# Streaming conv encoder layer on eight cores: a split of fp32 matmuls into two forms, changed to three fp16 matmuls, with more units split

## The chip, the cores and the metric

The kernel runs on all 8 cores of one Trainium2 chip, as one program with one launch. Each core computes its own frames and reads all weights itself. The metric is the device time in microseconds (us) of the slowest core; the median of 3 runs of the kernel before is 245.15 us (244.35 to 247.29).

## The reference

One layer of a streaming encoder and a final norm, all in fp32, for 1024 prompt frames and 64 frames of a running stream, D = 1024 channels:

```
h = rmsnorm(x);  z = h @ w_in                      # 1024 x 4608
mixer A: u = a * sigmoid(a_gate); causal depthwise conv of 31 taps; LayerNorm; swish; @ w_a_out (512 x 1024)
mixer B: b * conv3(c * v);                                                            @ w_b_out (512 x 1024)
x = x + (sigmoid(gA) * yA + sigmoid(gB) * yB) @ w_o          # 1024 x 1024
h = rmsnorm(x); g, v = h @ w_up (1024 x 5632); g = conv3(g)
x = x + (silu(g) * v) @ w_down (2816 x 1024);  y = rmsnorm(x)
```

The last rows of the inputs of the three convolutions are outputs too (the new states).

## The kernel before, in words

**Tiling.** Channels lie on the 128 partitions and frames along the row: 138 columns per core in most of the program, 140 where a conv of 3 taps needs history, 168 where the one of 31 taps does. A *unit* is the product of one output tile of 128 channels: 8 matmuls for an input of 1024 channels, 4 for 512, 22 for 2816. The units run in one order on TensorE: `AG AV` x4 (mixer A's gate and value), `BC BV BG` x4 (mixer B), `GB` x8, `YB` x8, `GA` x8, `YA` x8 (merge gates and the mixers' outputs), `WO` x8, `FG FV` x22 (a feature tile of the FFN: gate and value; "feature f" below), `DN` x8. Unit n writes PSUM bank n mod 6, so that it waits until unit n - 6 has been read out (`evacuated`).

**Weights.** 59 chunks of 16 tiles (1 MB) pass through a ring of 8 slots (`w_ring`). SyncE issues each transfer when TensorE, or the split, has left the slot.

**Split.** A *whole* unit multiplies fp32 weights as they come (line 529; each fp32 matmul is two records in the trace). In a *split* unit ScalarE writes the rounded weight `w_hi` (line 751, one piece of 8 tiles, 128x1024) and VectorE the rest `w_lo` in fp16 (line 1038, in halves of 128x512). TensorE then runs per tile one matmul of `w_hi` with the rounded input and its rest side by side (276 columns, line 546) and one of `w_lo` with the input in fp16 (138 columns, line 556). The two results lie beside each other in one bank and are added afterwards: ScalarE copies one out (line 757), VectorE adds the other. Split are `GA` 0 to 3, `WO`, `FV` 4 to 21, eight of the `FG`, and `DN`.

**Order.** Every engine's queue is written out by hand; semaphores connect them. VectorE has, in this order: mixer A's gates; the taps of the 31-tap conv for channel tiles 0 to 2 (93 instructions, line 984), with mixer B's bodies between; splits; the merge; the LayerNorm; per feature a gate, a value, a `COPY_PREDICATED` of history, three conv taps (lines 1193 and 1197), and pieces of the split for a feature 3 later. ScalarE rounds and does the activations; GpSimd (POOL) adds the conv's fourth channel tile, and per feature multiplies `f_act` and rounds it. Before `GA` 0, `GA` 2 and `GA` 4 TensorE waits for the LayerNorm's mean, variance and root on VectorE.

Of the kernel before, what the change touches and what calls it, by code (L numbers as in the profile page):

```python
# [21 lines left out]
F32 = mybir.dt.float32  # L22
# [53 lines left out]
def unit_tiles():  # L76
# [11 lines left out]
    for f in range(KF):  # L88
# [22 lines left out]
SCALE = 256.0  # L111

SPLIT_MERGE = 4
SPLIT_FROM = 4
SPLIT_GATES = range(SPLIT_FROM + 1, KF - 2, 2)
SPLIT_UNITS = sorted([GA(m) for m in range(SPLIT_MERGE)] + [WO(m) for m in range(KD)] +
                     [FV(f) for f in range(SPLIT_FROM, KF)] + [FG(f) for f in SPLIT_GATES] +
                     [DN(m) for m in range(KD)])

REST_UNITS = [n for n in SPLIT_UNITS if n not in [FG(f) for f in SPLIT_GATES]]

PIECE = CHUNK // 2
PIECE_RING = 7
# [7 lines left out]
LEAD = 3  # L132

EARLY_PIECES = 2

SPLIT_H2_AT = 1
# [7 lines left out]
def last_piece(m):  # L144
# [3 lines left out]

WO_FIRST = PIECE_OF[FIRST_TILE[WO(0)]]
WO_ROUNDED_BESIDE = [[], [], [0], [1], [], [2], [3, 4], [5]]
WO_SPLIT_AFTER = [[6], [7], [], [], [], [], [], []]
# [3 lines left out]

FFN_PIECES = [[PIECE_OF[FIRST_TILE[n]] for n in (FG(f), FV(f)) if n in SPLIT_UNITS] for f in range(KF)]
DOWN_FIRST = PIECE_OF[FIRST_TILE[DN(0)]]
SPLIT_EARLY = [q for pieces in FFN_PIECES for q in pieces][:EARLY_PIECES]  # L160
SPLIT_BESIDE = [[q for q in (FFN_PIECES[f + LEAD] if f + LEAD < KF else [DOWN_FIRST + f + LEAD - KF])
                 if q not in SPLIT_EARLY] for f in range(KF)]
SPLIT_LAST = list(range(SPLIT_BESIDE[-1][-1] + 1, last_piece(1) + 1))
SPLIT_AFTER = [range(last_piece(m + 1) + 1, last_piece(m + 2) + 1) if m + 2 < KD else [] for m in range(KD)]
# [11 lines left out]
X_PARTS = [(0, 2), (2, 4), (4, 6), (6, 8)]  # L176
X_PART_OF = [i for i, (a, b) in enumerate(X_PARTS) for _ in range(a, b)]
W_FIRST = CHUNK // 4
# [11 lines left out]
TAPS_FIRST, TAPS_BETWEEN = 9, 18  # L190
# [3 lines left out]
PRODUCTS = 4  # L194
# [6 lines left out]
def build_program():  # L201
    nc = bass.Bass("TRN2", target_bir_lowering=False)
    x_t = nc.dram_tensor("x_t", [P, KD, W_ALL], F32, kind="ExternalInput").ap()
    weights = nc.dram_tensor("weights", [CHUNKS, P, CHUNK * P], F32, kind="ExternalInput").ap()
    params = nc.dram_tensor("params", [P, N_PARAMS], F32, kind="ExternalInput").ap()
    norm1 = nc.dram_tensor("norm1", [P, KD], F32, kind="ExternalInput").ap()
# [6 lines left out]
    with ExitStack() as ctx:  # L213
# [7 lines left out]
        w_hi = sbuf("w_hi", [P, PIECE_RING, PIECE * P], F32R)  # L221
        w_lo = sbuf("w_lo", [P, PIECE_RING, PIECE * P], F16)
        x = sbuf("x", [P, KD, W_ALL])
        g1 = sbuf("g1", [P, KD])
# [76 lines left out]
        f_conv_acc = [sums[:, 0, s * W_OUT:(s + 1) * W_OUT] for s in range(2)]  # L301
# [52 lines left out]
        def bank_rest(n, width):  # L354

            return banks[:, n % BANKS, width:2 * width]

        def rest_there(n):

            return rest_out, REST_UNITS.index(n) + 1  # L360

# [5 lines left out]
        def evacuated(n):  # L367

            return bank_free[n % BANKS], n // BANKS + 1
# [8 lines left out]
        EARLY = 9 * (KA - CONV_DVE)  # L378

        TAPS_POOL = [(k, c) for k in range(TAPS_A) for c in range(CONV_DVE, KA)]  # L380

        with nc.Block() as block:
            @block.sync
            def _(sp):
                first = W_FIRST * P
                for i, (a, b) in enumerate(X_PARTS):
                    sp.dma_start(x[:, a:b, :], x_t[:, a:b, :]).then_inc(x_in[i], 16)
                    if i < 2:
                        sp.dma_start(w_ring[:, 0, i * first:(i + 1) * first],
                                     weights[0, :, i * first:(i + 1) * first]).then_inc(w_first[i], 16)  # L390
                sp.dma_start(w_ring[:, 0, 2 * first:], weights[0, :, 2 * first:]).then_inc(w_in[0], 16)
                for c in range(1, CHUNKS):
# [6 lines left out]
                    sp.dma_start(w_ring[:, c % RING, :], weights[c]).then_inc(w_in[c % RING], 16)  # L399
# [8 lines left out]
                sp.wait_ge(f_state_done, KF)  # L408
# [7 lines left out]
            def _(pool):  # L416
# [44 lines left out]
                def act_to_16(f):  # L461
                    pool.wait_ge(act_done, f + 1)
                    pool.tensor_copy(act_16[:, f, :], f_act[:, f % 2, :]).then_inc(act_16_done, 1)

                def rest_of_act(f):
# [5 lines left out]
                for f in range(KF):  # L471
# [5 lines left out]
                    if f >= 2:  # L477
                        rest_of_act(f - 2)
# [845 lines left out]
```

## Time and profile before

| | |
|---|---|
| median of 3 runs | 245.15 us |
| profiled execution, its own time | 244.67 us |
| span of its slowest core (1 of 8; 240.3 to 243.1) | 243.1 us |
| mean granted TensorE clock of that core | 0.958 |
| busy: PE, DVE, ACT, POOL | 223.6, 190.4, 129.4, 84.8 us |
| `w_lo` on DVE, 120 halves | 84.8 us, 746 ns each |
| `w_hi` on ACT, 60 pieces | 60.8 us, 1045 ns each |
| DMA | 64.06 MB, 264 GB/s over the span |

PE is TensorE, DVE VectorE, ACT ScalarE, POOL GpSimd. A duration is longer than the distance between two starts, since the next instruction begins before the last has ended; where engines are full, the distance of the starts is what counts. A busy PE may still be at half clock.

### The profile page before, as it was taken

The page shows a single profiled execution, that of the slowest core. Times are in us where ns is not written, and L with a number is a line of the kernel's source. Part 1 is how long each engine was busy: PE and PEld are TensorE (multiplying, and loading weights), DVE is VectorE, ACT ScalarE, POOL GpSimd, SP SyncE. Part 2 cuts the span into 40 slices and gives each one's busy share as a digit, 9 for nine tenths or more (in the row PEclk, how much of TensorE's full clock was granted, in tenths as well). Part 3 has the DMA queues.
Part 4 walks back from the last instruction along what each step waited for, and adds up shares of the span by engine and source line. Part 5 has one row for each costly group of instructions (what it writes and reads, how often), then busy time and mean ns, then how long its engine had stood idle before and what let it go on. Part 6 is the DMA issues. An engine that isn't in the chain of part 4 may idle for free.

```text
span 243.1 us, 6825 instructions; the slowest of 8 cores (240.3 to 243.1 us)
## 1 busy us (share of the span) xinstructions
PE 223.6 (92%) x1924; PEld 216.9 (89%) x1924; DVE 190.4 (78%) x557; ACT 129.4 (53%) x324; POOL 84.8 (35%) x188
## 2 busy tenths in 40 slices
PE   6499999999995999999999999999999979999870
PEld 5299999999995999999999999999999968999860
DVE  1222689999999649888678999999999978984944
ACT  3100113568470149756647766567774669793830
POOL 2001601775300010000046776677666770121231
PEclk9659999999999799999999999999999997999997
DMA  5999999999999498899978999999999996991002
GB/s 102 226 327 325 342 332 330 341 321 336 325 340 329 181 274 266 311 276 283 307 278 280 295 313 325 341 325 332 305 328 309 298 326 258 242 15 3 4 0 93
DMA packets 12516, 64.06 MB, mean 264 GB/s; under 512 B 3648, under 2 KB 4416, under 8 KB 5056
## 3 DMA queue, kind: packets, MB, share of 16 engines
q1 hardware_dynamic: 12192, 63.49, 85.9%
q8 instruction: 16, 0.26, 0.6%
q14 instruction: 20, 0.16, 0.4%
q10 hardware_dynamic: 288, 0.15, 0.2%
HBM read 62.89 MB, written 0.74 MB: 262 GB/s over the span
## 4 chain that ended last, share of the span: by engine, by line
PE 52%; DVE 20%; issue 15%; ACT 4%; DMA 4%; another core or an unknown queue 2%; DVEq 1%; SPq 1%; ACTq 0%; POOL 0%; POOLq 0%
PE banks L529 24%; PE banks L546 18%; PE banks L556 8%; DVE sums L984 6%; DVE w_lo L1038 4%; DMA x<-x_t 4%; ACT w_hi L751 2%; DVE conv_b L991 2%; DVE sums L1197 1%; DVE sums L1193 1%; DVE gate_rs L954 1%; DVE conv_b L988 1%; ACT gate_sig L710 1%; DVE merged L1254 1%
## 5 line engine op out<-in xcount | busy, mean ns | idle before, releaser
L1038 DVE SCALAR_TENSOR_TENSOR w_lo<-w_ring,w_hi 128x512 f16<-128x512 f32 x120 | 84.8, 746 | 3.0 <-ACT w_hi L751 2.7
L751 ACT ACTIVATE w_hi<-w_ring 128x1024 fp32r<-128x1024 f32 x60 | 60.8, 1045 | 1.4 <-DMA w_ring<-weights 1.4
L546 PE MATMUL banks<-h_parts,w_hi 128*128 128x276 f32 (+1 forms) x304 | 49.0, 302 | 0.0
L529 PE MATMUL banks<-h_norm,w_ring 128*128 128x138 f32 (+1 forms) x384 | 45.7, 282 | 0.0
L529 PEld LDWEIGHTS banks<-h_norm,w_ring 128*128 128x128 f32 x384 | 45.5, 190 | 0.0
L546 PEld LDWEIGHTS banks<-h_parts,w_hi 128*128 128x128 f32 x304 | 41.0, 189 | 0.3
L434 POOL TENSOR_TENSOR root_col<-mean_col,minus_half 128x2 f32<-128x2 f32 x3 | 2.1, 704 | 75.5 <-DVE mean_col L912 75.5
L546 PE MATMUL banks<-act_parts,w_hi 128*128 128x276 f32 x176 | 26.6, 306 | 1.8 <-DVE act_parts L1222 0.9
L529 PE MATMUL banks<-h_raw,w_ring 128*128 128x168 f32 x128 | 23.2, 345 | 4.5 <-DVE h_raw L934 3.2
L546 PEld LDWEIGHTS banks<-act_parts,w_hi 128*128 128x128 f32 x176 | 24.5, 200 | 2.6 <-issue 2.3
L529 PEld LDWEIGHTS banks<-h_raw,w_ring 128*128 128x128 f32 x128 | 21.6, 217 | 5.7 <-issue 5.7
L556 PE MATMUL banks<-h,w_lo 128*128 128x138 f16 (+1 forms) x304 | 25.6, 224 | 0.0
L984 DVE SCALAR_TENSOR_TENSOR sums<-u,par,sums 128x148 f32<-128x148 f32 x87 | 24.8, 371 | 0.0
L529 PE MATMUL banks<-squares,w_ring 128*128 128x140 f32 x160 | 21.1, 285 | 0.0
L871 ACT ACTIVATE f_silu<-f_conv 128x138 f32<-128x138 f32 x22 | 7.0, 319 | 25.8 <-DVE f_conv L1197 25.8
L556 PEld LDWEIGHTS banks<-h,w_lo 128*128 128x128 f16 x304 | 18.3, 97 | 2.6
L475 POOL COPY f_state<-f_gate 128x2 f32<-128x2 f32 x44 | 13.5, 338 | 18.0 <-DVE f_gate L1179 18.0
L529 PEld LDWEIGHTS banks<-squares,w_ring 128*128 128x128 f32 x160 | 19.7, 190 | 0.0
L486 POOL TENSOR_TENSOR f_act<-gated_a,f_silu 128x138 f32<-128x138 f32 x21 | 19.0, 905 | 0.0
L452 POOL TENSOR_TENSOR conv_a<-conv_a,tap_product 128x148 f32<-128x148 f32 x30 | 15.0, 499 | 8.0 <-ACT tap_product L719 4.2
L757 ACT ACTIVATE f_value_rest<-banks 128x138 f32<-128x138 f32 x38 | 10.3, 271 | 10.7 <-PE banks L556 6.8
L529 PE MATMUL banks<-h,w_ring 128*128 128x140 f32 (+1 forms) x128 | 15.7, 282 | 0.0
(127 smaller groups left out, 293.2 us busy)
## 6 DMA issues: line engine op xcount, KB each, us to landing
w_ring<-weights SPq DMA_DIRECT2D x58, 1024.0 KB, 11.4
x<-x_t SPq DMA_DIRECT2D x4, 168.0 KB, 7.0
w_ring<-weights SPq DMA_DIRECT2D x2, 256.0 KB, 6.2
w_ring<-weights SPq DMA_DIRECT2D x1, 512.0 KB, 9.6
par<-params SPq DMA_DIRECT2D x1, 295.0 KB, 10.6
y_t<-merged SPq DMA_DIRECT2D x1, 276.0 KB
y_t<-merged SPq DMA_DIRECT2D x1, 138.0 KB
y_t<-merged ACTq DMA_DIRECT2D x1, 138.0 KB
```

The costliest lines, as they stand in the source:

```text
L452: pool.tensor_tensor(conv_a[:, c, :], conv_a[:, c, :], product, ALU.add).then_inc(tap_pool, 1)
L475: kept = pool.tensor_copy(f_state[:, f, seg * HF:(seg + 1) * HF], f_gate[:, f % 2, at:at + HF])
L486: pool.tensor_tensor(f_act[:, (f - 1) % 2, :], f_value[:, (f - 1) % 2, :], f_silu[:, (f - 1) % 2, :], ALU.mult).then_inc(act_done, 1)
L529: last = pe.matmul(bank(n, width), w_ring[:, chunk % RING, at * P:(at + 1) * P], rhs(k), start=k == 0, stop=k == UNIT_K[n] - 1)
L546: last = pe.matmul(bank(n, 2 * width), w_hi[:, q % PIECE_RING, at * P:(at + 1) * P], parts(k), start=k == 0, stop=apart and k == UNIT_K[n] ...
L556: last = pe.matmul(bank(n + 1, width) if apart else bank_rest(n, width), w_lo[:, q % PIECE_RING, at * P:(at + 1) * P], low(k), start=apart ...
L751: act.activation(w_hi[:, q % PIECE_RING, :], raw_piece(q), ACT.Copy, scale=SCALE).then_inc(w_hi_done, 1)
L757: act.activation(dst, bank_rest(n, W_OUT), ACT.Copy, scale=scale).then_inc(rest_out, 1)
L871: act.activation(f_silu[:, f % 2, :], f_conv[:, f % 2, :], ACT.Silu).then_inc(silu_done, 1)
L984: dve.scalar_tensor_tensor(out, src, w, so_far, ALU.mult, ALU.add).then_inc(tap_a, 1)
L991: dve.scalar_tensor_tensor(out, shifted(k), weight(k), out, ALU.mult, ALU.add).then_inc(tap, 1)
L1038: split = dve.scalar_tensor_tensor(w_lo[:, q % PIECE_RING, cols], raw_piece(q)[:, cols], SCALE, w_hi[:, q % PIECE_RING, cols].bitcast(F32) ...
```

## The change

`w_hi` and both parts of the input become fp16, scaled so that the rests stay in range. A split unit is now three fp16 matmuls per tile into the same columns of one bank: `w_hi` x hi, `w_hi` x lo, then `w_lo` x hi. There are no separate results to add: the copies of line 757 and the additions go, and the scale is taken off where the bank is read. For mixer B, units `BC BV BG` 0 and 1 are split and those of 2 and 3 stay whole; all eight `GA`, and `FG` and `FV` 4 to 21, `WO` and `DN` are split (58 units of 8 tiles and 8 of 22, in place of 38 and 8). The `w_hi`/`w_lo` rings hold 14 pieces, not 7. VectorE writes a `w_lo` piece in one instruction of 128x1024. ScalarE takes the first of the three FFN taps; VectorE multiplies the value directly with the gate for features 4 on, and POOL keeps one subtraction per feature. The taps of the 31-tap conv stay on VectorE for three of four channel tiles; two of them now stand between the steps of mixer B's conv. At the start x comes in two transfers (with the norm's weights in front), and the first chunk in four.

```diff
-SPLIT_MERGE = 4
+SPLIT_B = 2
+SPLIT_MERGE = 8
 SPLIT_FROM = 4
-SPLIT_GATES = range(SPLIT_FROM + 1, KF - 2, 2)
+WHOLE_GATES = ()
-PIECE_RING = 7
+PIECE_RING = 14
-LEAD = 3
+LEAD = 4
-TAPS_FIRST, TAPS_BETWEEN = 9, 18
+TAPS_FIRST, TAPS_BETWEEN, TAPS_BESIDE_YB = 4, 2, 9
...
+                sp.dma_start(g1_and_x[:, 0:X_CUT], x_first).then_inc(x_in[0], 16)
+                sp.dma_start(w_ring[:, 0, 0:quarter], w_quarters[0]).then_inc(w_first[0], 16)
+                sp.dma_start(g1_and_x[:, X_CUT:], x_second).then_inc(x_in[1], 16)
+                for i in range(1, QUARTERS):
+                    sp.dma_start(w_ring[:, 0, i * quarter:(i + 1) * quarter], w_quarters[i]).then_inc(w_first[i], 16)
...
-                        last = pe.matmul(bank(n, 2 * width), w_hi[:, q % PIECE_RING, at * P:(at + 1) * P], parts(k),
-                                         start=k == 0, stop=apart and k == UNIT_K[n] - 1)
+                        pe.matmul(bank(n, width), rounded, hi(k), start=k == 0, stop=False)
+                        if need_lo:
+                            need_lo(k)
+                        pe.matmul(bank(n, width), rounded, lo(k), start=False, stop=False)
...
+                        last = pe.matmul(bank(n, width), w_lo[:, q % PIECE_RING, at * P:(at + 1) * P], hi(k),
+                                         start=False, stop=k == UNIT_K[n] - 1)
...
+                def lower_weights(q):
+                    dve.wait_ge(w_hi_done, q + 1)
+                    dve.scalar_tensor_tensor(w_lo[:, q % PIECE_RING, :], raw_piece(q), W_SCALE,
+                                             w_hi[:, q % PIECE_RING, :], ALU.mult, ALU.subtract).then_inc(w_lo_done, 1)
...
+                        dve.scalar_tensor_tensor(f_act[:, f % 2, :], bank(FV(f), W_OUT), ACT_SCALE * unscale(FV(f)),
+                                                 f_silu[:, f % 2, :], ALU.mult, ALU.mult).then_inc(act_done, 1)
```

How the queues move is shown by the order of instructions. VectorE from mixer A's third gate to the first taps; before:

```order
L967 COPY_PREDICATED u<-own,par 128x30
L951 TENSOR_TENSOR gate_in<-banks,rs 128x168
L954 TENSOR_TENSOR gate_rs<-gate_sig,rs 128x168
L958 TENSOR_TENSOR u<-banks,gate_rs 128x104
L960 TENSOR_TENSOR u<-banks,gate_rs 128x64
L964 COPY u<-u 128x30
L965 COPY_PREDICATED u<-own,par 128x30
L967 COPY_PREDICATED u<-own,par 128x30
L980 TENSOR_SCALAR sums<-u,par 128x148 x3
```

and in the change:

```order
L933 SCALAR_TENSOR_TENSOR h_lo<-h_norm,h_hi 128x140 x4
L891 SCALAR_TENSOR_TENSOR w_lo<-w_ring,w_hi 128x1024 x2
L912 TENSOR_TENSOR gate_in<-banks,rs 128x168
L915 TENSOR_TENSOR gate_rs<-gate_sig,rs 128x168
L919 TENSOR_TENSOR u<-banks,gate_rs 128x104
L921 TENSOR_TENSOR u<-banks,gate_rs 128x64
L925 COPY u<-u 128x30
L926 COPY_PREDICATED u<-own,par 128x30
L928 COPY_PREDICATED u<-own,par 128x30
L891 SCALAR_TENSOR_TENSOR w_lo<-w_ring,w_hi 128x1024 x4
L959 TENSOR_SCALAR sums<-u,par 128x148 x3
```

The rest of h (four more stand after the second gate) and six pieces of mixer B's weights now come ahead of the first tap.

VectorE from the last merge of `YB` to the root of the variance; before:

```order
L1055 TENSOR_TENSOR merged<-banks,gates_b 128x138 x7
L1069 TENSOR_TENSOR centred<-conv_a,sums 128x138 x4
L929 TENSOR_TENSOR total<-squares 128x138
L929 TENSOR_TENSOR total<-total,squares 128x138 x2
L1061 TENSOR_TENSOR gates_a<-banks,f_value_rest 128x138
L904 TENSOR_TENSOR picked<-sums,ident 128x138
```

and in the change:

```order
L886 TENSOR_TENSOR total<-total,conv_a 128x138 x2
L891 SCALAR_TENSOR_TENSOR w_lo<-w_ring,w_hi 128x1024
L1013 TENSOR_TENSOR merged<-banks,gates_b 128x138
L891 SCALAR_TENSOR_TENSOR w_lo<-w_ring,w_hi 128x1024
L1013 TENSOR_TENSOR merged<-banks,gates_b 128x138
L891 SCALAR_TENSOR_TENSOR w_lo<-w_ring,w_hi 128x1024
L1013 TENSOR_TENSOR merged<-banks,gates_b 128x138
L1026 TENSOR_TENSOR centred<-conv_a,sums 128x138 x4
L891 SCALAR_TENSOR_TENSOR w_lo<-w_ring,w_hi 128x1024
L886 TENSOR_TENSOR total<-squares 128x138
L886 TENSOR_TENSOR total<-total,squares 128x138 x2
L891 SCALAR_TENSOR_TENSOR w_lo<-w_ring,w_hi 128x1024
```

Pieces of `GA`'s weights now stand between the sum for the mean (`total<-total,conv_a`) and the one for the variance (`total<-total,squares`), and one between that and the root.

VectorE in the FFN, two features before (the second row is the value of the feature in front):

```order
L1174 TENSOR_TENSOR f_gate<-banks,f_gate_rest 128x140
L1155 SCALAR_TENSOR_TENSOR gated_a<-banks,f_value_rest 128x138
L1179 COPY_PREDICATED f_gate<-own,par 128x2x2
L1038 SCALAR_TENSOR_TENSOR w_lo<-w_ring,w_hi 128x512
L1193 TENSOR_SCALAR sums<-f_gate,par 128x138
L1038 SCALAR_TENSOR_TENSOR w_lo<-w_ring,w_hi 128x512
L1197 SCALAR_TENSOR_TENSOR sums<-f_gate,par,sums 128x138
L1197 SCALAR_TENSOR_TENSOR f_conv<-f_gate,par,sums 128x138
L1155 SCALAR_TENSOR_TENSOR gated_a<-banks,f_value_rest 128x138
```

and one feature in the change:

```order
L1120 COPY_PREDICATED f_gate<-own,par 128x2x2
L891 SCALAR_TENSOR_TENSOR w_lo<-w_ring,w_hi 128x1024
L1108 SCALAR_TENSOR_TENSOR f_act<-banks,f_silu 128x138
L1129 SCALAR_TENSOR_TENSOR sums<-f_gate,par,sums 128x138
L891 SCALAR_TENSOR_TENSOR w_lo<-w_ring,w_hi 128x1024
L1134 SCALAR_TENSOR_TENSOR f_conv<-f_gate,par,sums 128x138
```

Before, an odd feature splits one piece and an even one two; now every feature from 4 on has two, and one tap less.

## Rows read from the trace of the kernel before

**Rows 1.** Busy time by stretch: us, PE, PEld, DVE, ACT, POOL, clock, DMA share, GB/s

```profile
137.00:178.00 41.00, 41.00 (x398) 39.76 (x397) 40.06 (x101) 26.90 (x64) 28.32 (x60) 1.00 0.99 320
201.70:206.20 4.50, 4.50 (x24) 4.43 (x25) 3.52 (x7) 4.49 (x9) 0.43 (x1) 0.62 0.58 213
```

**Rows 2.** Chain of waits, FFN and DN on PE: start, us, what

```profile
147.89 1.96 PE banks L529 x16
149.85 1.03 PE banks L546 x8
150.88 0.50 PE banks L556 x8
...
207.61 2.85 PE banks L546 x22
210.46 1.37 PE banks L556 x22
```

**Rows 3.** Timeline of DVE, one feature of the FFN: start, us, instruction

```profile
145.94 0.29 DVE L1155 SCALAR_TENSOR_TENSOR gated_a<-banks,f_value_rest 128x138 f32<-128x138 f32 x1
...
146.22 0.68 DVE L1038 SCALAR_TENSOR_TENSOR w_lo<-w_ring,w_hi 128x512 f16<-128x512 f32 x1
146.82 0.36 DVE L1193 TENSOR_SCALAR sums<-f_gate,par 128x138 f32<-128x138 f32 x1
147.09 0.97 DVE L1038 SCALAR_TENSOR_TENSOR w_lo<-w_ring,w_hi 128x512 f16<-128x512 f32 x1
...
148.25 1.40 DVE L1038 SCALAR_TENSOR_TENSOR w_lo<-w_ring,w_hi 128x512 f16<-128x512 f32 x2
```

**Rows 4.** Timeline of DVE, splits while POOL is idle

```profile
95.61 3.69 DVE L1038 SCALAR_TENSOR_TENSOR w_lo<-w_ring,w_hi 128x512 f16<-128x512 f32 x6
```

**Rows 5.** Timeline of POOL, the FFN and the start of it

```profile
147.03 0.48 POOL L467 TENSOR_TENSOR act_parts<-f_act,act_parts 128x138 fp32r<-128x138 f32 x1
147.47 0.92 POOL L486 TENSOR_TENSOR f_act<-gated_a,f_silu 128x138 f32<-128x138 f32 x1
...
125.75 4.42 POOL L459 TENSOR_TENSOR squares<-h,rs 128x140 f32<-128x140 f32 x8 [1.94 <-ACT rs L698]
```

**Rows 6.** Timeline of ACT in the FFN

```profile
143.64 1.99 ACT L751 ACTIVATE w_hi<-w_ring 128x1024 fp32r<-128x1024 f32 x2
```

**Rows 7.** Timeline of DVE, mixers: first taps, taps alone, rest of h

```profile
34.16 1.10 DVE L980 TENSOR_SCALAR sums<-u,par 128x148 f32<-128x148 f32 x3
...
39.39 5.11 DVE L984 SCALAR_TENSOR_TENSOR sums<-u,par,sums 128x148 f32<-128x148 f32 x18
...
72.25 1.78 DVE L1029 SCALAR_TENSOR_TENSOR h_parts<-h_norm,h_parts 128x138 fp32r<-128x138 f32 x8
```

**Rows 8.** Timeline of PE: start, YB 6 and 7, FG 0, DN 1

```profile
11.97 6.72 PE L529 MATMUL banks<-h_raw,w_ring 128*128 128x168 f32 x24 [2.43 <-DVE h_raw L934]
...
79.21 3.78 PE L529 MATMUL banks<-q_b,w_ring 128*128 128x138 f32 x16 [2.79 <-DVE merged L1055]
...
118.22 3.29 PE L529 MATMUL banks<-h,w_ring 128*128 128x140 f32 x26
...
201.69 4.55 PE L546 MATMUL banks<-act_parts,w_hi 128*128 128x276 f32 x22
```

**Rows 9.** Timeline of DVE: LayerNorm (centred, root), the YA loop (two merges)

```profile
83.38 0.91 DVE L1069 TENSOR_TENSOR centred<-conv_a,sums 128x138 f32<-128x138 f32 x4
...
86.81 0.30 DVE L904 TENSOR_TENSOR picked<-sums,ident 128x138 f32<-128x138 f32 x1 [0.97 <-PE sums L565]
...
89.00 0.23 DVE L916 TENSOR_SCALAR root_diag<-ident,root_col 128x10 f32<-128x10 f32 x1
...
103.00 0.30 DVE L1117 TENSOR_TENSOR merged<-merged,gated_a 128x138 f32<-128x138 f32 x1
...
103.94 0.30 DVE L1117 TENSOR_TENSOR merged<-merged,gated_a 128x138 f32<-128x138 f32 x1
```

**Rows 10.** The page: what the DMA engines moved, 40 slices of 6.08 us

```profile
GB/s 102 226 327 325 342 332 330 341 321 336 325 340 329 181 274 266 311 276 283 307 278 280 295 313 325 341 325 332 305 328 309 298 326 258 242 15 3 4 0 93
```

More of the change, by code:

```diff
@@ L163 @@
-SPLIT_LAST = list(range(SPLIT_BESIDE[-1][-1] + 1, last_piece(1) + 1))
-SPLIT_AFTER = [range(last_piece(m + 1) + 1, last_piece(m + 2) + 1) if m + 2 < KD else [] for m in range(KD)]
+GA_FIRST, WO_FIRST = len(B_UNITS), len(B_UNITS) + len(GA_UNITS)
+F_FIRST = WO_FIRST + KD
+DN_FIRST = F_FIRST + len(F_UNITS)
+SPREAD_PIECES = lambda first, counts: [list(range(first + sum(counts[:i]), first + sum(counts[:i + 1])))
+                                       for i in range(len(counts))]
+B_BEFORE_LAST_GATE = min(2, len(B_UNITS))
@@ L173 @@
     N_PARAMS += _count
-X_PARTS = [(0, 2), (2, 4), (4, 6), (6, 8)]
-X_PART_OF = [i for i, (a, b) in enumerate(X_PARTS) for _ in range(a, b)]
-W_FIRST = CHUNK // 4
+X_HALF = KD // 2
+X_CUT = KD + X_HALF * W_ALL
+QUARTERS = 4
+W_FIRST = CHUNK // QUARTERS
 WARM_UP = 9
@@ L384, in _ @@
             def _(sp):
[L385 to L391, printed above, removed]
+                quarter = W_FIRST * P
+                sp.dma_start(g1_and_x[:, 0:X_CUT], x_first).then_inc(x_in[0], 16)
[3 more added lines that the diff above has]
+                    sp.dma_start(w_ring[:, 0, i * quarter:(i + 1) * quarter], w_quarters[i]).then_inc(w_first[i], 16)
                 for c in range(1, CHUNKS):
@@ L490, in _ @@
[L490 to L503 removed]
+                pool.wait_ge(f_gate_done, KF)
@@ L737, in _ @@
-                for k in range(KD):
-                    act.activation(h_norm_low[:, k, :], h_norm[:, k, C_X2 - C_CV:], ACT.Copy,
-                                   scale=1 / SCALE).then_inc(h_norm_16, 1)
+                    act.activation(c_gate[:, j % 2, :], bank(BC(j), W_CV), ACT.Copy,
+                                   scale=unscale(BC(j))).then_inc(evacuated(BC(j))[0], 1)
+                    for q in B_BESIDE[j]:
+                        round_weights(q)
+                    conv_a_products(j * per_b, per_b)
@@ new lines, in _ @@
+                    for q in GA_ROUNDED_BESIDE_GB[m]:
+                        round_weights(q)
+                for q in (2, 3, 4):
+                    round_weights(GA_FIRST + q)
+                for c in range(KA):
+                    act.wait_ge(centred_done, c + 1)
+                    act.activation(squares[:, c, 0:W_X2], centred[:, c, :], ACT.Square).then_inc(sq_done, 1)
+                merge_gate(GA(0), gates_a[:, 0, :], 0)
+                round_weights(GA_FIRST + 5)
+                merge_gate(GA(1), gates_a[:, 1, :], 1)
@@ L945, in _, with gate_u @@
                 dve.wait_ge(par_in, 16)
-                for j in range(KA):
+                def gate_u(j):
                     s = j % 2
@@ L984, in conv_a_tap @@
                         dve.scalar_tensor_tensor(out, src, w, so_far, ALU.mult, ALU.add).then_inc(tap_a, 1)
-                def conv3(out, shifted, weight, tap, done):
-                    dve.tensor_scalar(out, shifted(0), weight(0), None, ALU.mult).then_inc(tap, 1)
-                    for k in range(1, 3):
-                        dve.wait_ge(tap, done + k)
-                        dve.scalar_tensor_tensor(out, shifted(k), weight(k), out, ALU.mult, ALU.add).then_inc(tap, 1)
                 dve.wait_ge(pads, 2)
@@ L1048, in _ @@
                 for m in range(KD):
-                    if m == 1:
-                        dve.wait_ge(tap_a, len(taps))
-                        dve.wait_ge(tap_pool, len(TAPS_POOL))
-                        add_up([conv_a[:, c, 0:W_X2] for c in range(KA)], W_X2, ADD_X, lambda c: None)
                     dve.wait_ge(unit_done, YB(m) + 1)
@@ L1199, in _ @@
-                    tap(0)
-                    for q, half in beside[1:2]:
-                        split_weights(q, [half])
-                    tap(1)
-                    for q, half in beside[2:]:
-                        split_weights(q, [half])
-                    tap(2)
+                    acc = f_conv_acc[f % 2]
+                    dve.wait_ge(tap_first, f + 1)
+                    dve.scalar_tensor_tensor(acc, g[:, 1:1 + W_OUT], col("dw_f", KF + f), acc,
+                                             ALU.mult, ALU.add).then_inc(tap_f, 1)
@@ L1206, in _ @@
+                    for q in pieces[1:]:
+                        lower_weights(q)
+                    dve.wait_ge(tap_f, 2 * f + 1)
+                    dve.scalar_tensor_tensor(f_conv[:, f % 2, :], g[:, 2:2 + W_OUT], col("dw_f", 2 * KF + f), acc,
+                                             ALU.mult, ALU.add).then_inc(tap_f, 1)
                     if f == SPLIT_H2_AT:
```

665 lines of the change are left out of this document (293 added, 372 removed).

## The prediction

> **What bounds the kernel now.** I read the page first: PE is busy 92% of the span, which says little about limits, so the next view was busy time by stretch. In the FFN, 137 to 178 us, PE is busy 41.0 of 41.0 us and DVE 40.06 [rows 1]: two engines are full at once. The chain of waits gives PE's prices. A whole unit takes 1.96 us; a split one 1.03 + 0.50, 1.57 from start to start with its neighbour of 1.07; in DN, 22 tiles take 2.85 + 1.37 = 4.22 [rows 2]. The timeline of DVE then shows what fills it: value, half a split, tap, half, tap, two halves, tap [rows 3]. In the first part DVE is the engine with the queue as well: 38.1 us without a pause lie between the first taps and the rest of h [rows 7], and PE stands 2.79 us for a merge and runs 16 records in 3.78 us afterwards [rows 8], where the full clock does them in 1.96. So the kernel is bound by PE and DVE together, and an edit that relieves only PE moves the bound to DVE.
>
> **PE.** One fp16 matmul of 138 columns takes 0.50/8 = 1.37/22 = 63 ns from start to start [rows 2], also in a run of 22. Three per tile are 0.188 us, so a split unit costs 1.51 us and a DN unit 66 x 0.0627 = 4.14. Newly split are 20 units (6 of mixer B, 4 GA, 10 FG): 20 x (1.96 - 1.51) = 9.0 us. The 38 already split save 0.06 each = 2.3; eight DN save 0.08 each = 0.6. PE has 11.9 us less. For this pass the Trainium skill speaks against the change: "TensorE: Matmul & The Clock Gate", Back-to-back issue gap, puts a stream of weight load and matmul pairs at about 81 ns for 128 columns. By that an estimate of the split unit is 24 x 81 ns = 1.94 us, no cheaper than a whole one. The trace has 63 ns in the same kind of stream, and I take that.
>
> **DVE, price of a split piece.** The instruction of 128x1024 is not in the trace. Six halves without POOL take 3.69 us [rows 4], 0.60 from start to start. The 0.68 us of 512 elements against the 0.29 of 138 give 1.04 ns per element (0.39/374) [rows 3], so 512 more cost 0.53. A piece is then 0.60 + 0.53 = 1.14 us. Lower end: 1.07, the slope alone over 1024. Upper end: 1.5, two halves as they ran beside POOL's multiply (0.97 and 0.68 us less the overlap of 0.08) [rows 3, 5]. I take 1.14, because that POOL instruction of 0.92 us goes, and one of about 0.48 us remains per feature, for which I add 0.1. On this the Trainium skill has a rule, "SBUF — State Buffer", Who interferes with whom: DVE with two SBUF inputs and a reading GpSimd lock each other out for the whole instruction. By it an estimate is up to 0.48 us per feature, up to 10 us in the FFN. The row of 0.97 against 0.68 shows a half slowed by 0.29 us while POOL worked 0.9 us, not blocked for it.
>
> **DVE, stage by stage** (times of the trace before; then the shift).
> 1. *Up to the first taps.* Before, they start at 34.16. Ahead of them now stand 8 rests of h (1.78 us for eight [rows 7], with gaps 1.9) and six pieces of mixer B (6.8): 42.9. Mixer B's first units wait for them: `BG` 1 ends when its piece is there and used, 44.4, after 11.6 us for six units that took 11.8 whole. So on PE **the splitting of mixer B brings nothing**.
> 2. *Taps and mixer B.* 38.1 us hold 93 taps of 0.28 (5.11/18 [rows 7]) and 12 us for four bodies of mixer B. With taps between its dependent steps a body loses some of its latency: I take 0.5 us off each, 9.7 in all (0 to 4 less are the ends). 84 taps and the bodies then end at 42.9 + 23.7 + 9.7 = 76.3. Four merges, nine taps, one piece and the sum of the conv (1.0) bring the mean's input to 82.0. PE gets there at 44.4 + 11.8 + 15.7 + 7.8 = 79.7 and waits 2.3 us.
> 3. *LayerNorm.* Three pieces and merges, the four subtractions (0.9 [rows 9]) and another piece come ahead of the sum for the variance: 82.0 + 4.0 + 0.9 + 1.1 + 0.9 = 88.9. PE has done two GA by 85.3 and waits 3.6 us. One more piece, then the root (86.81 to 89.23, 2.4 [rows 9]): 92.4. PE runs four GA (6.1) and YA (7.8) and is through at 106.8. DVE has two pieces of GA, 2.8 us of LayerNorm and two pieces of WO: 99.8, then eight steps of 0.94 [rows 9] with three pieces between: 110.7. WO 0 starts at about 109.2, its last three tiles follow at 111.5, and WO ends at 121.7. ScalarE keeps up here.
> 4. *Start.* Ahead of the last part of x before lie 512 rows of 1.3 KB and 256 of 2 KB; now, up to the second quarter of the first chunk, 256 of 2.7 KB and 256 of 2 KB. The bytes are the same (1.2 MB); the first two slices moved only 102 and 226 GB/s where rows of 8 KB later give 325 [rows 10], so the count matters. By bytes nothing is gained before PE's run at 11.97 [rows 8], by count a third of 9 us. I take -2.0 (0 to -3), which shifts all that follows. FG 0 then starts at T = 119.7; before 118.2 [rows 8].
> 5. *FFN.* The root of x2 reaches POOL at T + 7.5 (125.75 [rows 5]); there DVE begins. Features 0 and 1 hold four pieces, their taps and values and the eight rests of h2, beside 4.42 us of POOL work: 3.4 + 4.0 + 1.9 + 1.3 = 10.6, T + 18. Features 2 to 4 still multiply the value twice: 3.9, 3.9, 3.6. From 5 on a feature is two pieces 2.28 + value and copy 0.28 + two taps 0.54 + 0.1 = **3.2 us** [rows 3, 4], against 3.04 on PE and 3.33 per feature now (6.67 a pair). PE gets the bank of `FV` f when DVE has reached feature f - 2, so the slower engine sets the pace. Feature 21 ends at T + 84.1, its act is rounded and split at T + 85.8, DN 0 ends at T + 86.2. Before, it ended at 201.69, T + 83.5 [rows 8]. ScalarE has two roundings (1.99 us [rows 6]) and four short instructions of 0.2 to 0.3, about 2.9 us per feature: second, not first.
> 6. *DN.* Seven units of 4.14 are 29.0. Before the last act PE stands for some 4 us, and the 22 matmuls of [rows 8] that took 4.55 instead of 2.85 us at a clock of 0.62 [rows 1] come again: +1.6. Before, this part took 243.1 - 201.7 = 41.4 us: 29.5 for seven units, 1.7 for the clock, and 10.2 of waits and tail. Of these I take off 2.0, since no result has to be added to another and twice as many pieces lie ready (0 and 3 are the ends). Now 29.0 + 1.6 + 8.2 = 38.8.
>
> Sum: 119.7 + 86.2 + 38.8 = 244.7 us of span against 243.1, so +1.6. The profiled execution's own time was 244.67, 0.5 below the median of 245.15; on the median it is **246.7 us**. The weights are no limit: 64 MB at 325 GB/s are 197 us, and a feature of 3.2 us asks for 328 GB/s with chunks landed well ahead.
>
> **Rivals.**
> - *PE stays the bound and gains what it saves.* For it: its 11.9 us are sure, and the 2.79 us stand with its half clock (1.8) may go too. Against: the DVE count above. It needs DVE's piece at 1.07 or less and mixer B's bodies well under 2.4 us: 70 pieces x 0.07 = 5 us and some 4 from the bodies leave PE to set the FFN. Time: 245.15 - 11.9 + some 3 of waits left = 236; half of it 240. Chance 0.27.
> - *DVE pays more per piece (the other side).* In the FFN 44 pieces stand in line. If the wide instruction and POOL's subtraction hold each other up as the halves did, a piece is 1.25 to 1.5 us, a feature 3.45 to 3.9: 44 x 0.11 = +5 to 44 x 0.36 = +16 us. It decides from 1.22 us a piece on (+3.5). Time 251 to 262, more likely the lower end. Chance 0.17.
> - *Three matmuls with a weight load each run slower than the one kind alone*, since hi and lo alternate on the same weights. At 75 ns a feature takes 3.6 us on PE and the time is 246.7 + 7 + 3 = 257. The 63 ns are for one kind in a row. Chance 0.05.
> - *My stages 1 to 3 hit, with less or more waiting by a few us*: the forecast's own family, 241 to 250. Chance 0.51.
>
> **How the numbers follow.** A measurement of this kernel tells about 2% from no change, 240.2 to 250.1 us. The range is 238 to 252: it takes in the forecast's family, half of the first rival and the low end of the second. Faster by over 2%: 0.27; within: 0.51; slower: 0.17 + 0.05 = 0.22.
>
> **What would show it.** DVE busy without a pause from 25 us to the end of mixer A; the first taps at about 41; PE waiting for the mean and the variance, 2 to 4 us each, with half clock after; a feature at 3.2 us, PE's FFN with short waits for DVE at each `FV`; a piece at 1.2 us duration; 1.5 us for a split unit. Wrong: a feature at 3.04 us with DVE idle in it (first rival), a piece over 1.3 us (second), a split unit over 1.6 us (third), or PE in no wait at the LayerNorm (stages 2 and 3).

## The result, and the profile after

The change makes the kernel **slower: 259.9 us** median of 4 runs (257.19 to 263.24), against 244.75 for the kernel before on the same chip; the ratio is 1.058, with a 95% interval of 1.043 to 1.073. Forecast were 246.7 us, with 238 to 252 as the range; the time lies 7.9 us above it. Medians here hold every run; ratios leave out runs in which a die was disturbed, so where the two differ, the ratio is the number to take. The profiled execution took 259.55 us, with a span of 257.7.

The page after, of core 3: busy time by engine, the clock and the DMA engines' rate in 40 slices of 6.44 us, and three groups of instructions (busy us, mean ns of one, idle time before them).

```profile
PE 236.5 (92%) x2564; PEld 228.5 (89%) x2564; DVE 187.4 (73%) x477; ACT 142.1 (55%) x304; POOL 60.9 (24%) x95
...
PEclk9988888888888868888888888889999997998896
...
GB/s 145 292 305 329 338 324 328 313 331 337 277 258 207 252 262 289 155 126 243 287 314 179 221 253 271 305 317 350 323 352 324 337 325 339 241 8 3 0 3 88
...
L891 DVE SCALAR_TENSOR_TENSOR w_lo<-w_ring,w_hi 128x1024 f16<-128x1024 f32 x80 | 97.1, 1228 | 4.2 <-ACT w_hi L686 4.2
L477 POOL TENSOR_TENSOR act_lo<-f_act,act_hi 128x138 f16<-128x138 f32 x21 | 22.9, 1092 | 44.2 <-ACT act_hi L823 44.2
```

PE should have had 12 us less to do and has 13 us more (223.6 before); DVE is busy 3 us less. A piece of `w_lo` lasts 1.23 us; 1.2 was forecast. Before reading further one has to see all cores:

```profile
core 2: 254.6 us, clock 0.863
core 3: 257.7 us, clock 0.858
core 4: 257.4 us, clock 0.957
core 5: 257.6 us, clock 0.956
core 6: 245.0 us, clock 0.977
```

Yet core 5 ends at the same time, at a clock of 0.956. So the clock is not what makes the kernel slow, and I read **core 5**. Its PE timeline (start, us, instruction), in mixer B and in the FFN:

```profile
40.56 0.22 PE L536 MATMUL banks<-h_lo,w_hi 128*128 128x140 f16 x1
40.68 0.22 PE L533 MATMUL banks<-h_hi,w_hi 128*128 128x140 f16 x1
40.81 0.22 PE L536 MATMUL banks<-h_lo,w_hi 128*128 128x140 f16 x1
...
42.03 0.66 PE L540 MATMUL banks<-h_hi,w_lo 128*128 128x140 f16 x8
...
44.62 0.65 PE L540 MATMUL banks<-h_hi,w_lo 128*128 128x138 f16 x8
...
161.03 0.22 PE L536 MATMUL banks<-h_lo,w_hi 128*128 128x140 f16 x1
161.09 0.22 PE L533 MATMUL banks<-h_hi,w_hi 128*128 128x140 f16 x1
161.15 0.22 PE L536 MATMUL banks<-h_lo,w_hi 128*128 128x140 f16 x1
```

The same two matmuls in turn start 0.125 us apart in mixer B and 0.061 apart in the FFN, at full clock in both. The eight `w_lo` matmuls of a unit, of which only the first has a wait, follow one another at 0.061 everywhere ((0.65 - 0.22)/7). A split unit of mixer B takes 2.46 to 2.6 us (42.03 to 44.62), one of the FFN 1.46. (The first two or three matmuls of a unit still start 0.06 us apart, also in mixer B.) The code differs in one thing: in mixer B and `GA`, `normed_unit` gives `split_unit` two functions, so that **each of the 16 `w_hi` matmuls has a semaphore wait of its own**, fulfilled long ago; in the FFN the waits stand once, ahead of feature 4. The order of PE there:

```order
L533 MATMUL banks<-h_hi,w_hi 128x138 [waits h_hi_done]
L536 MATMUL banks<-h_lo,w_hi 128x138 [waits h_lo_done]
L533 MATMUL banks<-h_hi,w_hi 128x138 [waits h_hi_done]
```

The milestones of core 5 in the same timeline: the waits for mean and variance, the first `FG`, and `DN` 0, 2, 3 and 4.

```profile
80.34 0.47 PE L548 MATMUL sums<-total,mean_of_a 128*128 128x138 f32 x2 [1.03 <-DVE total L886]
87.37 0.47 PE L548 MATMUL sums<-total,mean_of_a 128*128 128x138 f32 x2 [1.47 <-DVE total L886]
...
129.12 3.29 PE L515 MATMUL banks<-h,w_ring 128*128 128x140 f32 x26
...
212.41 0.55 PE L540 MATMUL banks<-act_hi,w_lo 128*128 128x138 f16 x3
...
221.89 1.52 PE L540 MATMUL banks<-act_hi,w_lo 128*128 128x138 f16 x22
...
227.19 0.22 PE L540 MATMUL banks<-act_hi,w_lo 128*128 128x138 f16 x1 [1.07 <-issue]
227.85 1.19 PE L540 MATMUL banks<-act_hi,w_lo 128*128 128x138 f16 x11 [0.44 <-issue]
...
234.22 1.52 PE L540 MATMUL banks<-act_hi,w_lo 128*128 128x138 f16 x22
```

`FG` 0 starts at 129.1, 9.4 us after the forecast; `DN` 0 ends at 213.0, 83.9 us later (86.2 forecast); from there to the end are 44.6 us (38.8). So the loss has **two places: the units with waits, and DN**. In DN a unit takes 4.0 us (4.14 forecast), but `DN` 3 and 4 took 12.3 us together (from 221.89, the `w_lo` of `DN` 2, to 234.22, the `w_lo` of `DN` 4). PE stands there by "issue": it waits for nothing that the profile shows. Such gaps lie at other times on each core, and the slowest of eight counts. From the root of x2 to the last mean the eight cores took 106.6 to 113.4 us; before, 108.5 to 110.3.

### The profile page after: what moved, and what is told of

Its sections match the earlier page's. It is cut to its first block, busy times and chain, and to the rows that moved or that the text cites. A ratio compares the mean times of both kernels' runs of the same rounds, so it can differ in the third digit from the quotient of the medians.

```text
span 257.7 us, 7834 instructions; the slowest of 8 cores (245.0 to 257.7 us)
## 1 busy us (share of the span) xinstructions
PE 236.5 (92%) x2564; PEld 228.5 (89%) x2564; DVE 187.4 (73%) x477; ACT 142.1 (55%) x304; POOL 60.9 (24%) x95
## 4 chain that ended last, share of the span: by engine, by line
PE 77%; issue 7%; ACT 5%; DVE 4%; DMA 4%; SPq 1%; DVEq 1%; ACTq 0%
PE banks L515 32%; PE banks L536 15%; PE banks L533 15%; PE banks L540 13%; DMA w_ring<-weights 4%; ACT w_hi L686 2%; DVE f_conv L1134 1%; ACT sums L811 1%; ACT f_gate L805 1%; DVE merged L1167 1%; DVE w_lo L891 1%; SPq L404 0%; PE sums L548 0%; PE sums L560 0%; DVE total L886 0%
## 5 line engine op out<-in xcount | busy, mean ns | idle before, releaser
L891 DVE SCALAR_TENSOR_TENSOR w_lo<-w_ring,w_hi 128x1024 f16<-128x1024 f32 x80 | 97.1, 1228 | 4.2 <-ACT w_hi L686 4.2
L686 ACT ACTIVATE w_hi<-w_ring 128x1024 f16<-128x1024 f32 x80 | 81.7, 1043 | 2.2 <-DMA w_ring<-weights 2.1
L536 PE MATMUL banks<-h_lo,w_hi 128*128 128x138 f16 (+1 forms) x464 | 74.4, 235 | 1.6 <-DVE h_lo L1052 0.9
L533 PE MATMUL banks<-h_hi,w_hi 128*128 128x138 f16 (+1 forms) x464 | 74.2, 236 | 0.2
L536 PEld LDWEIGHTS banks<-h_lo,w_hi 128*128 128x128 f16 x464 | 47.7, 103 | 4.0 <-issue 1.7
L533 PEld LDWEIGHTS banks<-h_hi,w_hi 128*128 128x128 f16 x464 | 47.7, 103 | 3.5 <-issue 1.6
L540 PE MATMUL banks<-h_hi,w_lo 128*128 128x138 f16 (+1 forms) x464 | 41.5, 237 | 0.0
L540 PEld LDWEIGHTS banks<-h_hi,w_lo 128*128 128x128 f16 x464 | 33.0, 104 | 0.4
L533 PE MATMUL banks<-act_hi,w_hi 128*128 128x138 f16 x176 | 25.6, 239 | 3.9 <-issue 1.8
L536 PE MATMUL banks<-act_lo,w_hi 128*128 128x138 f16 x176 | 25.6, 239 | 1.3 <-POOL act_lo L477 1.0
```

What stands on the lines that cost most here:

```text
L533: pe.matmul(bank(n, width), rounded, hi(k), start=k == 0, stop=False)
L536: pe.matmul(bank(n, width), rounded, lo(k), start=False, stop=False)
L540: last = pe.matmul(bank(n, width), w_lo[:, q % PIECE_RING, at * P:(at + 1) * P], hi(k), start=False, stop=k == UNIT_K[n] - 1)
L686: act.activation(w_hi[:, q % PIECE_RING, :], raw_piece(q), ACT.Copy, scale=W_SCALE).then_inc(w_hi_done, 1)
L891: dve.scalar_tensor_tensor(w_lo[:, q % PIECE_RING, :], raw_piece(q), W_SCALE, w_hi[:, q % PIECE_RING, :], ALU.mult, ALU.subtract).then_inc ...
```

## The experiments

**The waits.** The first run takes them away, the second adds them in the FFN.

```diff
-   lambda k: pe.wait_ge(h_hi_done, KD), lambda k: pe.wait_ge(h_lo_done, KD))
+   lambda k: k == 0 and pe.wait_ge(h_hi_done, KD), lambda k: k == 0 and pe.wait_ge(h_lo_done, KD))
```

> The changed kernel with one edit: in the split units of mixer B and of GA the two semaphore waits stand before the first tile's matmuls only, not before all 16. Theory 'waits': a matmul with a wait of its own starts 0.127 us after the one ahead, one without 0.061; so six units of mixer B and eight GA fall from 2.5 us to about 1.5. VectorE's own two idle stretches for mixer B's banks (2.4 and 3.1 us) go, the mean comes some 4 to 5 us earlier, and the last four GA save 4 us: time 251 us (248 to 254), about 1.02 to 1.03 of before. Rival 'alternation or memory': hi and lo in turn on the same weights, or VectorE's wide w_lo beside them, cost the 0.127 us; then nothing moves: 257 to 261 us, matmuls still 0.127 apart in mixer B and GA.

Measured: 248.76 us, ratio 1.023 (1.015 to 1.030). In mixer B a unit now takes 1.46 us, on core 7:

```profile
36.04 0.66 PE L540 MATMUL banks<-h_hi,w_lo 128*128 128x140 f16 x8
37.51 0.66 PE L540 MATMUL banks<-h_hi,w_lo 128*128 128x140 f16 x8
38.97 0.65 PE L540 MATMUL banks<-h_hi,w_lo 128*128 128x138 f16 x8
```

```diff
+ again = (lambda k: pe.wait_ge(h2_hi_done, KD), lambda k: pe.wait_ge(h2_lo_done, KD))
- split_unit(FG(f), W_F, lambda k: h_hi[:, k, :], lambda k: h_lo[:, k, :])
+ split_unit(FG(f), W_F, lambda k: h_hi[:, k, :], lambda k: h_lo[:, k, :], *again)
```

(and the same for `FV`.)

> The changed kernel with a wait (long since fulfilled) before each hi and lo matmul of the split units of features 4 to 21 as well. Theory 'waits': these 36 units go from 1.47 to about 2.5 us, less the 0.2 us each in which they now wait: 257 + 36 x 0.85 = about 290 us (280 to 295). Rival 'alternation or memory': a fulfilled wait costs nothing, 257 to 262 us.

Measured: 279.04 us, ratio 1.148 (1.143 to 1.154). The units of the FFN now take 2.5 us, on core 5:

```profile
171.42 0.66 PE L540 MATMUL banks<-h_hi,w_lo 128*128 128x140 f16 x8
174.06 0.65 PE L540 MATMUL banks<-h_hi,w_lo 128*128 128x138 f16 x8
176.52 0.66 PE L540 MATMUL banks<-h_hi,w_lo 128*128 128x140 f16 x8
```

That is 19 us more by the medians and 22 by the ratios, not the 30 that I named, and just under the range of 280 to 295. From the root of x2 to the last mean the cores took 133.5 to 137.0 us. On core 5 the 36 units themselves grew by the 31 us forecast (from the first `w_lo` run to the last 87.5 us, before 56.6). But from there to the end it took 43.1 us in place of 53.3: VectorE had run ahead, so that `DN` 0 waits for no last tile, and DN has shorter gaps. Theory "waits" has both runs right in sign and in the length of a unit, and the rival falls: alternating matmuls beside the same `w_lo` pieces run at 0.061 us.

**Mixer B whole**, with the waits and without.

```diff
-SPLIT_B = 2
+SPLIT_B = 0
```

> The changed kernel with mixer B's twelve units all whole (no piece split there), the waits of GA left as they are. Theory 'waits': six units fall from 2.5 to 1.96 us (-3.2 us on PE) and VectorE has six pieces less (-6.8 us) ahead of the taps: the mean comes 4 to 7 us earlier, 253 us (250 to 256). Prediction's step 'the splitting of mixer B brings nothing on PE and costs VectorE': the same sign. A third theory, that the loss lies in the FFN or in DN: 256 to 261 us.

Measured: ratio 1.025 (1.018 to 1.032), against 1.058.

> Both edits: waits once per unit, and mixer B whole. If VectorE bounds the part up to the LayerNorm's mean, it gains its 6.8 us of pieces against the kernel with the waits once alone: 248 us (245 to 251). If PE bounds there, the three splits of 0.5 us each for two j are lost and it is equal or up to 3 us slower than that kernel.

Measured: 247.44 us, ratio 1.017 (1.012 to 1.021); with mixer B split it was 1.023 (1.015 to 1.030). The intervals overlap: without the waits the splitting of mixer B makes no difference that these runs tell. With them it costs.

**The gaps in DN.** Spans of this last kernel reach from 234.5 to 244.4 us. Core 4, the slowest: the timeline, then the stretches around the gap (granted clock third from the end).

```profile
212.74 0.35 PE L540 MATMUL banks<-act_hi,w_lo 128*128 128x138 f16 x3
216.27 2.34 PE L540 MATMUL banks<-act_hi,w_lo 128*128 128x138 f16 x19 [3.19 <-issue]
```

```profile
200.00:210.00 10.00, 10.00 (x129) 10.00 (x128) 8.95 (x11) 10.00 (x16) 1.43 (x1) 0.76 1.09 169
210.00:220.00 10.00, 6.81 (x85) 6.69 (x83) 6.02 (x7) 4.58 (x8) 2.02 (x3) 0.76 0.46 8
```

And its DMA queues from 205 to 213 us: packets, MB, share of 16 engines.

```profile
DMA packets 2122, 0.32 MB, mean 40 GB/s; under 512 B 2102, under 2 KB 2102, under 8 KB 2102
q1 hardware_dynamic: 2121, 0.31, 108.0%
q8 instruction: 1, 0.02, 2.4%
```

The DMA engines are full and move 40 GB/s: these are the stores of the mixers' states, 2,048 rows of 120 and 8 bytes, which SyncE issues behind the last chunk of weights. Beside them runs the queue that brings programs, in blocks of 16 KB. A block normally took 0.6% of 16 engines over 10 us, about 1 us of one engine; beside the stores it took 2.4% of 8 us, 3 us of one. On this the Trainium skill, "Runtime: NRT & Kernel Launch", Instruction fetch mechanics, says that a sequencer fetches its program in blocks of 16 KiB, 256 instructions, by its own DMA queue, and that the cost is mostly hidden. The trace agrees on the blocks: that queue brought 22 of 16 KB on each core in the change and 16 before, and PE's records, a weight load with each matmul, are 2 x 2564 and 2 x 1924, which by 256 to a block are 20 and 15. The gap of 3.19 us says that the cost is not hidden here. After the gap, matmuls started 0.115 us apart until 222 us, the lower of the clock's two levels.

The records of the blocks tie the gaps to them. The block of core 4 was under way from 211.93 to 214.98 us, and PE went on at 216.27, 1.3 us later. In the profile of the change, PE has 21 gaps by "issue" of over 0.3 us in `WO` and the FFN, on all eight cores, and each ends 0.8 to 1.7 us after such a block has landed; the kernel before has none there. They stand beside weights alone, so small rows are not their only cause. Of the gaps in DN the two longest end so too (3.61 us on core 7, 2.50 on core 0, 1.5 and 1.4 us after a block); the short ones of core 5 begin before its block of 225.56 to 228.29 has landed, and do not follow it in this way.

First I moved the stores.

```diff
+                    if c == 28:
...
+                        for seg, (ua, ca) in enumerate(((U_SEG - HA, CV_SEG - HB), (LB, LB))):
+                            sp.dma_start(state_a[seg], u[:, :, seg, ua:ua + HA]).then_inc(stored, 16)
+                            sp.dma_start(state_b[seg], cv[:, :, seg, ca:ca + HB]).then_inc(stored, 16)
```

> The kernel with waits once and mixer B whole, and one more edit: the four stores of the mixers' states (2,048 rows of 120 and 8 bytes) are issued after chunk 28, near 95 us, and not behind the last chunk, beside the first DN units. Theory 'fetch': TensorE's stalls without a releaser in DN (3.2 to 4.5 us on the slowest cores, half clock after) come from its own program's blocks of 16 KB that wait beside these small rows; they go, all cores pass DN in about 107 us from the root of x2 to the last mean, and the time falls from 247.4 to 242 us (239 to 245). Rival 'more instructions than the sequencer can take' (each split unit has 24 matmuls in 1.5 us): stalls stay wherever they are, 246 to 249 us.

> The kernel before, with the same stores after chunk 28. Theory 'fetch': its matmuls last twice as long, so blocks are wanted half as often, and the stalls there are 0.2 to 0.8 us: 0 to 2 us faster (ratio 0.99 to 1.00). If the stores matter as much here, 3 us or more.

A miss in the time: 254.23 us, ratio 1.042 (1.036 to 1.048), and 251.92, ratio 1.036 (1.032 to 1.040), for the kernel before. But the gaps went where the stores went. In DN 1 to 7 one gap by "issue" was left on the eight cores, of 0.81 us, and from the root of x2 to the last mean seven cores took 105.0 to 106.7 us and the eighth 107.8 (105.3 to 113.7 with the stores late). The gap had moved with the stores, to `WO` on core 1:

```profile
122.50 0.87 PE L541 MATMUL banks<-h_hi,w_lo 128*128 128x138 f16 x6 [12.64 <-issue]
```

```profile
110.00:120.00 10.00, 0.00 (x0) 0.00 (x0) 1.00 (x4) 0.62 (x2) 0.00 (x0) 0.76 0.91 86
```

12.64 us without one matmul, while DMA is busy 0.91 at 86 GB/s. PE's next block was under way from 119.85 to 121.04 us, and the matmuls went on 1.5 us later. The small rows of this core were through by about 104 us: from 111 to 119.8 us only 12 of 102 packets are under 512 bytes, and the packets of 8 KB of weights took 1.7 us each on the mean from 104 to 119 us, where it was 0.4 from 70 to 95. So the engines stay slow for some 15 us after the rows; the other cores store at the same time, but whether that is the reason no run shows. In the kernel before, seven of the cores then stand 1.8 to 4.5 us by "issue" at the root of x2, and it loses 3.6% too. What I had left out: at 95 us chunks of weights stand behind the stores as well.

Two further edits were made on top of the early stores. On VectorE two `w_lo` pieces of `GA` went behind the LayerNorm's subtractions:

```diff
-GA_SPLIT_BESIDE_YB = [[], [], [], [0], [1], [2], [3], []]
+GA_SPLIT_BESIDE_YB = [[], [], [], [0], [1], [], [], []]
...
-                lower_weights(GA_FIRST + 4)
+                lower_weights(GA_FIRST + 2)
                 add_up([squares[:, c, 0:W_X2] for c in range(KA)], W_X2, ADD_MEAN,
                        lambda c: dve.wait_ge(sq_done, SQ_LN + c + 1))
...
```

(The later pieces move back with them, so that one still stands ahead of the sum for the variance and one between it and the root.)

> The kernel with states early, and on VectorE two w_lo pieces of GA moved from ahead of the LayerNorm's subtractions to behind them. Theory 'VectorE's queue delays the variance' (TensorE waits 3.5 us there): the sum for the variance comes 2.3 us earlier, of which 1.5 to 2.3 us reach the end: 240 us (237 to 243). Rival: the last GA wait for their later pieces instead, no gain.

Against 254.23 it gave 252.67 us: less than two per cent, with overlapping intervals (1.037, 1.031 to 1.042, against 1.042). Whether it reached the end is open; the trace shows the step itself: mean to variance 4.8 us on every core in place of 7.0.

```diff
-WHOLE_GATES = ()
+WHOLE_GATES = (6, 10, 14, 18)
```

> The kernel with states early, and the gates of features 6, 10, 14 and 18 whole. Prediction's step 'VectorE sets the FFN's pace' (3.09 us a feature measured, TensorE's two units 2.94): four pieces less are 4.5 us on VectorE, TensorE has 4 x 0.47 = 1.9 us more; gain 1 to 2.5 us against the kernel with states early. If TensorE or ScalarE set the pace: 0 to 2 us slower.

250.23 us, ratio 1.028 (1.023 to 1.032), against 1.042 (1.036 to 1.048) without: 1.5%, or 3.6 us. From the root of x2 to the last mean it took 102.9 to 103.7 us on all cores, against 105.0 to 107.8. So VectorE set the FFN's pace, as forecast; the gain is larger than I named.

Then the rows instead of the place. POOL copies the states into one tile, and the stores go out late as before, as 512 rows of 480 and 32 bytes:

```diff
+ pool.tensor_copy(kept_a[:, seg, :, :], u[:, :, seg, ua:ua + HA]).then_inc(kept_done, 1)
+ pool.tensor_copy(kept_b[:, seg, :, :], cv[:, :, seg, ca:ca + HB]).then_inc(kept_done, 1)
...
- sp.dma_start(state_a[seg], u[:, :, seg, ua:ua + HA]).then_inc(stored, 16)
+ sp.dma_start(state_a[seg], kept_a[:, seg, :, :]).then_inc(stored, 16)
```

> The kernel with waits once and mixer B whole; the mixers' states are copied by POOL into one compact tile after the LayerNorm's root (POOL is idle there), and stored behind the last chunk as before, in 512 rows of 480 and 32 bytes in place of 2,048 rows of 120 and 8 bytes. Theory 'fetch' (TensorE's program blocks wait beside many small rows): no stall over 1 us without a releaser in DN, all cores take 105 to 107 us from the root of x2 to the last mean as with the states early, and nothing is lost at WO: 243 us (240 to 245) against 247.4. Rival 'the bytes or the place count, not the rows': 246 to 249 us.

> The kernel before with the states stored from the compact tile. Its matmuls last longer and its stalls in DN are 0.2 to 0.8 us: 0 to 1.5 us faster than before (ratio 0.993 to 1.000).

> The changed kernel as it is (a wait ahead of each matmul in mixer B and GA kept), with the states stored from the compact tile. If the two causes add: 259.9 less 3 to 5 us, 255 to 257 us. If the small rows cost nothing: 258 to 261 us.

| kernel, with the compact stores | ratio to before | with the 2,048 rows |
|---|---|---|
| waits once, mixer B whole | 0.982 (0.975 to 0.988) | 1.017 (1.012 to 1.021) |
| before | 0.994 (0.991 to 0.998) | 1 |
| the change as it is | 1.026 (1.019 to 1.033) | 1.058 (1.043 to 1.073) |

The same edit is worth 3.5% and 3.2% of the time to the three matmuls and 0.6% to the kernel before. Both larger gains exceed what I had named: 252.1 us for the change with compact stores, against 255 to 257. The sizes are less sure than the signs. Each ratio is taken on one chip, but the columns come from different ones (the kernel before took 242.9 to 244.9 us on them), and 0.982 rests on two runs of five.

Where the gain lies is plain for the change. With compact stores it has no gap by "issue" in DN on any core, and takes 106.3 to 106.8 us from the root of x2 to the last mean, where it took 106.6 to 113.4. Its gap of some 2.4 us in `WO` on cores 4 and 5 was absent as well; that one lies ahead of the stores, so a part of the 3.2% need not be theirs. In the FFN gaps of 0.3 to 1.4 us stay. The first kernel of the table has no gap in DN 1 to 7 either, and takes 106.6 to 107.8 us, and 109.0 on two cores whose granted clock there was 0.81 (I had named 105 to 107). The rival, that bytes or place count and not the rows, falls: both stayed as they were.

Last, everything that had gained, together:

> All edits that gained: waits once, mixer B whole, states compact, the variance's sum ahead of two pieces, four gates whole. From the runs so far: 247.4, less 4 (stalls in DN), less 1.6 (variance), less 3 to 4 (gates): 238 us (235 to 241), 0.98 of before. If the gains overlap: 241 to 243.

Ratio **0.964 (0.956 to 0.973)**, faster than both kernels (six runs from 235.31 to 248.73 us, median 242.65). The profiled one took 235.69 us; all its cores end within 3.4 us, from 230.7 to 234.1:

```profile
span 234.1 us, 7412 instructions; the slowest of 8 cores (230.7 to 234.1 us)
...
PEclk9999999999999999979999999999999997999995
```

## Why the prediction was wrong

The sum was 119.7 + 86.2 + 38.8 = 244.7 us; core 5 has 129.1 + 83.9 + 44.6 = 257.6.

- **PE, 1.51 us a split unit: the first step that failed, for 14 of 58 units.** Where no wait stands ahead it is 1.46 to 1.47, and 63 ns [rows 2] was right, alternation or not. In mixer B and `GA` it is 2.46 to 2.6, and so the term "20 units x 0.45 us" had the wrong sign for ten of its 20: a whole unit takes 1.96. I had read the matmuls and passed over what stands ahead of each. Before, no split unit had a wait ahead of every matmul, so that the trace had no price for it. The waits cost 14 x 1.0 us of PE; taking them away gave 3.5% of the time, 8 to 9 us, on the measured ratios.
- **The rule of 81 ns.** By the estimate from the Trainium skill's "TensorE: Matmul & The Clock Gate", Back-to-back issue gap, a unit would have taken 1.94 us. The trace has 1.46 without and 2.46 with waits, so the measurement decides against it at both ends. The same page, Step-by-step: what each phase is for, has about 62 ns per MATMUL for a decode in the sequencer's software. The step in the trace is 125 - 61 = 64 ns; that it is this path was not tested.
- **The third rival** (three matmuls slower than 63 ns, 257 us, chance 0.05) has nearly the right time by the wrong mechanism. Its reason, hi and lo in turn on the same weights, fell in the first two experiments.
- **DVE, a piece at 1.14 us**: right, 1.14 from start to start (29.91 and 31.05 us), 1.22 in duration. (The upper end of 1.5 was added up wrongly; its terms give 1.57.) The second rival fell. POOL's subtraction grew instead, from 0.48 us [rows 5] to 1.1 on the 20 that run beside pieces of `w_lo`; the one that does not, at 144.27 us, took 0.45. This delayed nothing in the FFN that I see, since POOL is idle 44 us before it. By the estimate from the Trainium skill's "SBUF — State Buffer", Who interferes with whom, DVE would lose up to 0.48 us per feature; the trace agrees that one of the two stands, and it is POOL, while DVE's pieces there have 1.208 to 1.226 us.
- **Stage 1.** Forecast 40.9 for the first taps (with the -2.0), measured 38.97. The start gained 3 to 4 us, not 2: the root of x is there at 19.7, before 23.6. `BG` 1 ended at 45.1, for which the forecast had 42.4 by DVE; PE's waits bound it. "Splitting brings nothing" held in the change without its waits.
- **Stages 2 and 3.** Mean ready at 80.3 (forecast 80.0) after 1.0 us of waiting, not 2.3; variance at 87.4 (86.9), waited 1.5, not 3.6, because PE itself was slower; root on PE at 92.9 (90.4). Then four `GA` at 2.6 us and not 1.5 are 4.4 of the 9.4 us by which `FG` 0 is late. `WO` holds another 2.36 us by "issue", which end 1.6 us after a block of the program landed, and 1.64 for the last `h_lo`.
- **FFN.** 3.09 us a feature, forecast 3.2; DVE is busy 27.0 of 27.0 us from 178 to 205. Right in its mechanism, shown by the four whole gates, and 2.3 us too long in its size.
- **DN, 38.8 us: the second step that failed**, by 5.8 us. Units of 4.0 us were right (4.14); the term "waits and tail 8.2" took the waits of before and subtracted. PE now starts a matmul each 0.061 us, where half of them took 0.13, and so asks for its program sooner; the blocks queue with small rows. Without these gaps the term would have been near: the change with compact stores takes 37.3 to 38.3 us from the end of `DN` 0 to the end. In the sum the program's fetch stood at nothing. The trace of the kernel before shows gaps by "issue" in DN on five cores, of 0.4 to 1.1 us, and none over 0.3 on its slowest, which I had read.
- **The clock.** The forecast took 1.00 outside the waits. 0.81 on two cores in the profiled execution slowed their first part (mean at 86.0, not 80.3). What sets this value is not settled; it did not show in the profile of the kernel with all edits.

## What to carry to other kernels

Before pricing short matmuls, look at what each one carries: a semaphore wait in a loop over tiles is free where a tile takes 0.24 us (`YA` 0 has one per tile, and its records start 0.12 us apart as elsewhere) and doubles a matmul of 0.061. Where an engine's instructions get shorter, its program has to come faster: look for gaps by "issue" that end just after a block of the program has landed, and for small rows on the DMA engines beside or ahead of them, and compare all cores, since the slowest counts. At the end of the kernel the 2,048 rows cost 0.6% in one kernel and about 3% in the other, with not one line of them changed; in the middle they cost both.

## What the runs showed of the hardware that I had not expected

- A fulfilled semaphore wait ahead of a matmul: 0.125 us from start to start, against 0.061 without, at full clock. At a granted clock of 0.81 it is 0.126 with and 0.071 without.
- 2,048 stores of 120 and 8 bytes, 0.13 MB, kept the DMA engines busy for some 8 us, at 40 GB/s with all else; PE stood 3.19 us in DN. Issued near 95 us, they were followed by some 15 us in which packets of 8 KB of weights took 1.7 us in place of 0.4, and PE stood 12.64 us in `WO`.
- PE goes on 0.8 to 1.7 us after a block of 16 KB of its program has landed, in all 21 gaps of over 0.3 us in `WO` and the FFN.
- A granted clock of 0.81 for some 157 us on two cores of a die, while the two others had 1.00 but for single stretches of 3.4 us at 0.5.
- A POOL subtraction of 128x138 takes 1.1 us beside VectorE's `w_lo` pieces and 0.45 us without one.
